# Experts by units of up to 128 gathered rows, with every fourth output product in plain fp32

## The chip, the cores and the metric

One core of one Trainium2 chip runs the whole program. The metric is the device time of one execution in microseconds; a profiled execution adds a trace, whose span runs from the first to the last instruction.

## The reference

A stack of layers in float32 on 512 tokens of width 1,024. Two of them (layers 0 and 1 below) end in a mixture of experts, and only that part is touched:

```python
def moe_ffn(h, w_router, b_router, w_gate, w_up, w_down):
    scores = jax.nn.sigmoid((h @ w_router).astype(jnp.float32))
    biased = scores + b_router.astype(jnp.float32)
    grouped = biased.reshape(n_tok, N_GROUPS, EXPERTS_PER_GROUP)
    ...  # best group of 4 by the sum of its two best, then its two best experts
    wts = wts / jnp.sum(wts, axis=-1, keepdims=True)
    hid = jax.nn.silu(jnp.einsum('td,edf->tef', h, w_gate)) * jnp.einsum('td,edf->tef', h, w_up)
    hid = hid * gate[:, :, None].astype(hid.dtype)
    return jnp.einsum('tef,efd->td', hid, w_down)
```

There are 16 experts in 4 groups of 4; a token picks one group, and in it two experts. An expert has 1,024 x 256 gate and up weights and 256 x 1,024 down weights. Ahead of it stands a layer norm with a scale and a shift (h), behind it `ALPHA * x + gate * y` and the next norm.

## The kernel before

Large products are made in parts: an fp32 operand is split into a rounded high part (float32r, a cast on ScalarE) and the remainder (a subtract on VectorE), and TensorE takes three products, high by high, high by low and low by high. All engines have programs of their own, held together by semaphores; each stage of the program is a block at whose end the engines meet. TensorE, VectorE, ScalarE and GpSimd take instructions in the order written; SP issues the weight loads in the order written, each behind the wait for its buffer.

For the experts there are four stages a layer. `layer_norm` (L1056) makes h with features on the partitions and the router's logits, 32 small products per half (L1087). `route` (L2074) turns h to tokens on partitions (L2104), computes the groups, counts and places on VectorE, and gathers: the tokens are sorted by group into 7 blocks of 128 slots by products with a permutation matrix (L2124, 128 matmuls of 448 columns), and the gates likewise (L2130). `expert_products` (L2276) runs over 28 pairs of a block and one of its group's four experts: 24 matmuls of 512 columns for gate and up (L2300 to L2302), sigmoid on ScalarE (L2356), two products on VectorE (L2382, L2385), two transposes (L2308), the split of the hidden (L2361, L2390), and 12 matmuls for the output (L2324 to L2326), which accumulate in PSUM over the four experts of a block. Each pair loads three weight pieces of 1 MB into a ring of 6 (L2404); ScalarE casts each (L2345), VectorE subtracts (L2370, in place of the raw piece). After each block the sums are split again (L2350, L2375). `scatter_tokens` (L2411) multiplies by the turned permutation (L2421, 112 matmuls), and VectorE adds to x (L2456, L2458), while GpSimd sums the chunks for the next norm (L1049, L1053).

TensorE takes the pairs in a fixed, interleaved order, ahead by half a unit so that the hidden of one pair is made under the products of the next:

```python
        for n in range(N):
            if n + 1 < N:
                gate_up(n + 1, 0)
            turn(n)
            if n + 1 < N:
                gate_up(n + 1, 1)
            down(n)
```

Elsewhere, linear layers run the same three products (L146 to L148, with L471 and L481 for the split), and the next stage opens with a norm's mean in plain fp32 (L235, L236, then L136). L735 is a load of 1 MB that GpSimd issues in other stages.

Of the kernel before, what the change touches and what calls it, by code (L numbers as in the profile page):

```python
# [14 lines left out]
P = 128  # L15
# [15 lines left out]
SLOTS = 7  # L31
MOE_RING = 6
MOE_HI = 4
# [1022 lines left out]
def layer_norm(K, name, total, gain, bias, modulate, logits=False):  # L1056
# [7 lines left out]
    sq = lambda c: K.scr[:, c * S:(c + 1) * S]  # L1064
    inverse = K.scr_q[0:ST, 0:P]
    shift = K.cols[:, 0:DC]
    by_gpsimd = (1, 3, 5)

    def pe_(pe):
# [14 lines left out]
        for c in range(DC if logits else 0):  # L1084
            pe.wait_ge(*((made.sem, made.at(c // 2 + 1)) if c % 2 else (made_s.sem, made_s.at(c // 2 + 1))))
            for t in range(ST):
                ins = pe.matmul(K.ps[:, t, 0:16], K.h(c)[:, t * P:(t + 1) * P], K.wr[:, c, :], start=(c == 0), stop=(c == DC - 1))  # L1087

    def v_(v):
# [7 lines left out]
        for c in range(DC):  # L1097
            v.scalar_tensor_tensor(out=K.x(c), in0=K.x(c), scalar=gain[:, c:c + 1], in1=K.ps[:, 6, :], op0=ALU.mult,
                                   op1=ALU.mult).then_inc(norm.up(), 1)
            if modulate and c % 2 == 1:  # L1100
# [3 lines left out]
                v.tensor_scalar(K.h(c), K.x(c), modulate[0][:, c:c + 1], shift[:, c:c + 1], ALU.mult, ALU.add).then_inc(made.up(), 1)  # L1104

    def s_(s):
        for c in range(DC):
# [3 lines left out]
            s.activation(sq(c % 4), K.x(c), ACT.Square).then_inc(sqr.up(), 1)  # L1111
        s.wait_ge(summed.sem, summed.at(DC))
        s.activation(inverse, K.ps[0:ST, 4, 0:P], ACT.Sqrt, bias=K.eps(LN_EPS)[0:ST, :]).then_inc(sd.up(), 1)
        if modulate:
            s.wait_ge(shifted.sem, shifted.at(2))
        for c in range(DC):
            s.wait_ge(norm.sem, norm.at(c + 1))
            if modulate and c % 2 == 0:
                s.activation(K.h(c), K.x(c), ACT.Identity, scale=modulate[0][:, c:c + 1], bias=shift[:, c:c + 1]).then_inc(made_s.up(), 1)
                s.wait_ge(made_s.sem, made_s.at(c // 2 + 1))  # L1120
            if c not in by_gpsimd:
                if modulate and c % 2 == 1:
                    s.wait_ge(made.sem, made.at(c // 2 + 1))
                s.activation(K.x(c), K.x(c), ACT.Identity, bias=bias[:, c:c + 1]).then_inc(K.sig("s_step").up(), 1)

    def g_(g):
        if modulate:
            g.tensor_tensor(shift, bias, modulate[0], ALU.mult).then_inc(shifted.up(), 1)
            g.wait_ge(shifted.sem, shifted.at(1))
            g.tensor_tensor(shift, shift, modulate[1], ALU.add).then_inc(shifted.up(), 1)  # L1130
        for c in by_gpsimd:
            if modulate:
                g.wait_ge(made.sem, made.at(c // 2 + 1))
            else:
# [939 lines left out]
def route(K, hT, Pm, Pm_t, const, group_of, w_src, moe):  # L2074

    sg, st = K.sig("router_sigmoid"), K.sig("v_step")
    turned, raw, hi_ready, lo_ready = K.sig("h_turned"), K.sig("h_copied"), K.sig("h_token_hi"), K.sig("h_token_lo")
    onehot_ready, counted, placed = K.sig("groups_ready"), K.sig("groups_counted"), K.sig("slots_ready")
    perm, spread, gates, gathered_gates = (K.sig(n) for n in ("permutation", "slots_spread", "gates_ready", "gates_gathered"))
    got_hi, got_lo, out_hi, out_lo = (K.sig(n) for n in ("gathered_hi", "gathered_lo", "gathered_hi_out", "gathered_lo_out"))  # L2080
    chosen = K.sig("block_groups")
    at = P + SLOTS * P
    strict, iota, slot_no, block_no = const[:, 0:P], const[:, P:at], const[:, at:at + SLOTS], const[:, at + SLOTS:at + 2 * SLOTS]
    G4 = [P, 4 * ST, 4]
    big = 1.0e30
    buf = lambda i: K.scr[:, i * 64:(i + 1) * 64]
    g4 = lambda i: buf(i).rearrange("p (g e) -> p g e", e=4)
    small = lambda i: K.scr[:, 1024 + i * 16:1024 + (i + 1) * 16]
    t4 = lambda i: small(i).rearrange("p (t g) -> p t g", g=4)
    m4 = K.scr[:, 1280:1284]  # L2090
    cum, tot, pre = (K.scr[:, 1312 + 16 * i:1328 + 16 * i] for i in range(3))
    count, blocks, first, pos = (K.scr[:, 1376 + 4 * i:1380 + 4 * i] for i in range(4))
    chosen_f = K.scr[:, 1408:1408 + SLOTS]
    tok = lambda buf, t, d0, n: buf[:, t * D + d0:t * D + d0 + n]
    HALF = SLOTS * P // 2
    gathers = [(half, d) for half in range(2) for d in range(DC)]

    def pe_(pe):
        for n in range(2 * ST):
            t, half = n // 2, n % 2  # L2100
            if n >= 4:
                pe.wait_ge(raw.sem, raw.at(n - 3))
            for c in range(4):
                ins = pe.transpose(K.ps[:, 4 + n % 4, c * P:(c + 1) * P], K.h(4 * half + c)[:, t * P:(t + 1) * P],  # L2104
                                   K.ident[:, :])
            ins.then_inc(turned.up(), 1)
        pe.wait_ge(onehot_ready.sem, onehot_ready.at(1))
        pe.matmul(K.ps[:, 3, 0:16], strict, small(1), start=True, stop=True)
        pe.matmul(K.ps[:, 3, 16:32], K.ones[:, :], small(1), start=True, stop=True).then_inc(counted.up(), 1)
        pe.wait_ge(placed.sem, placed.at(1))  # L2110
        for t in range(ST):
            ins = pe.matmul(K.ps[:, 2, t * P:(t + 1) * P], pos[:, t:t + 1].to_broadcast([P, P]), K.ident[:, :],
                            start=True, stop=True)
        ins.then_inc(spread.up(), 1)
        pe.wait_ge(perm.sem, perm.at(ST))
        pe.wait_ge(hi_ready.sem, hi_ready.at(2 * ST))
        pe.wait_ge(lo_ready.sem, lo_ready.at(2 * ST))
        for n, (half, d) in enumerate(gathers):
            slots = slice(half * HALF, (half + 1) * HALF)
            for part, bank, ready, out in ((K.t1r, 0, got_hi, out_hi), (K.t2r, 4, got_lo, out_lo)):  # L2120
                if n >= 2:
                    pe.wait_ge(out.sem, out.at(n - 1))
                for t in range(ST):
                    ins = pe.matmul(K.ps[:, bank + n % 2, 0:HALF], tok(part, t, d * P, P), Pm[:, t, slots],  # L2124
                                    start=(t == 0), stop=(t == ST - 1))
                ins.then_inc(ready.up(), 1)
        pe.wait_ge(gates.sem, gates.at(1))
        for b in range(SLOTS):
            for t in range(ST):
                ins = pe.matmul(K.ps[:, 3, 32 + 16 * b:48 + 16 * b], Pm[:, t, b * P:(b + 1) * P].bitcast(F32),  # L2130
                                buf(0)[:, t * 16:(t + 1) * 16], start=(t == 0), stop=(t == ST - 1))
        ins.then_inc(gathered_gates.up(), 1)

    def s_(s):
# [1788 lines left out]
```

## Time and profile before

| | us |
|---|---|
| median of 3 runs | 3400.13 (3390.85 to 3403.4) |
| span of the profiled execution | 3393.1 |
| TensorE matmul busy | 3118.5 (92%) |
| VectorE busy | 2229.8 (66%) |
| ScalarE busy | 1341.7 (40%) |
| GpSimd busy | 749.7 (22%) |

The profiled execution has no time of its own beside its span; the median of the runs is 7 us above that. PE is TensorE's matmul, PEld its weight load, DVE VectorE, ACT ScalarE, POOL GpSimd, SP SyncE. Matmuls are pipelined: one's duration is longer than the step to the next. PEclk is the granted clock of TensorE, where 1.00 is 2.4 GHz and 0.50 is 1.2 GHz. The busy shares are means over stages with different limits, so the stretches below are cut by stage.

### The profile page before, as it was taken

Reading aid. Unit: us, or ns where it says so; the run is one execution under the profiler, and the core shown is the slowest. Engines: PE = TensorE matmul, PEld = TensorE weight load, DVE = VectorE, ACT = ScalarE, POOL = GpSimd, SP = SyncE. Lnnn points to the kernel's source line nnn. Section 1 sums busy time; section 2 is a strip of 40 time slices with the busy share of each in tenths; the row PEclk is TensorE's granted clock in tenths of the full one; section 3 lists DMA queues with packets and bytes.
Section 4 is the critical chain, followed back from the end, with each engine's and each line's share of the span. In section 5 each row is a group of like instructions: output and inputs, shape, how many; then the busy total and the mean of one; then the engine's idle time right before and its main releaser. Section 6 shows DMA issues by size and latency. Waiting matters only on the chain. (4 is left out here: it accounts for less than half of the span.)

```text
span 3393.1 us, 47466 instructions
## 1 busy us (share of the span) xinstructions
PE 3118.5 (92%) x19158; PEld 2528.9 (75%) x19158; DVE 2229.8 (66%) x3348; ACT 1341.7 (40%) x1913; POOL 749.7 (22%) x679
## 2 busy tenths in 40 slices
PE   8986888999999688999899798899999998999999
PEld 7883667887785567888686587777888887777887
DVE  6888756996787765799564674554533695755424
ACT  2234634774322643677322322232222436622322
POOL 0227511001134722000350241211000246410000
PEclk8996888999998888899999898999999998999999
DMA  7740003995552000799122000022222222222222
GB/s 279 265 169 16 1 19 151 373 374 203 176 179 75 1 23 38 276 375 353 62 87 81 14 4 2 2 81 87 87 99 100 87 89 71 72 87 87 99 91 83
DMA packets 62282, 408.81 MB, mean 120 GB/s; under 512 B 7664, under 2 KB 9328, under 8 KB 14960
## 3 DMA queue, kind: packets, MB, share of 16 engines
q1 hardware_dynamic: 56304, 363.84, 29.6%
q0 software_dynamic: 5760, 41.95, 3.5%
q8 instruction: 152, 2.49, 0.3%
q14 instruction: 66, 0.54, 0.1%
HBM read 396.31 MB, written 2.10 MB: 117 GB/s over the span
## 5 line engine op out<-in xcount | busy, mean ns | idle before, releaser
L146 PE MATMUL ps<-t_part,weight_hi 128*128 128x512 f32 x2024 | 802.6, 397 | 18.5 <-DVE scr_part L519 13.2
L148 PE MATMUL ps<-t_part,ring_lo 128*128 128x512 f32 x2024 | 792.9, 392 | 0.0
L471 ACT CAST weight_hi<-ring 128x2048 fp32r<-128x2048 f32 x140 | 267.3, 1909 | 742.1 <-PE ps L148 742.1
L147 PE MATMUL ps<-scr_part,weight_hi 128*128 128x512 f32 x1384 | 544.3, 393 | 0.0
L481 DVE TENSOR_TENSOR ring_lo<-ring,weight_hi 128x2048 fp32r<-128x2048 f32 x140 | 334.6, 2390 | 280.2 <-ACT weight_hi L471 280.1
L146 PEld LDWEIGHTS ps<-t_part,weight_hi 128*128 128x128 f32 x2024 | 383.6, 190 | 101.9 <-issue 14.9
L148 PEld LDWEIGHTS ps<-t_part,ring_lo 128*128 128x128 f32 x2024 | 383.4, 189 | 81.0
L147 PEld LDWEIGHTS ps<-scr_part,weight_hi 128*128 128x128 f32 x1384 | 263.8, 191 | 57.5 <-issue 3.3
L147 PE MATMUL ps<-big_part,weight_hi 128*128 128x512 f32 x768 | 300.6, 391 | 0.0
L147 PEld LDWEIGHTS ps<-big_part,weight_hi 128*128 128x128 f32 x768 | 145.3, 189 | 30.2
L1049 POOL TENSOR_TENSOR h<-x 128x512 f32<-128x512 f32 x4 | 9.1, 2279 | 649.7 <-DVE x L2458 649.7
L190 POOL TENSOR_TENSOR big<-big 128x512 f32<-128x512 f32 x28 | 53.1, 1897 | 433.3 <-ACT big L183 431.1
L700 DVE SCALAR_TENSOR_TENSOR big<-t,c_act,big 128x256 f32<-128x256 f32 x252 | 141.9, 563 | 9.0
L3599 DVE SCALAR_TENSOR_TENSOR big<-ps,rstd 128x512 f32<-128x512 f32 x64 | 44.1, 689 | 146.5 <-PE ps L148 146.3
L146 PE MATMUL ps<-weight_hi,t_part 128*128 128x256 f32 x384 | 110.5, 288 | 1.7 <-DVE ring_lo L481 1.7
L147 PE MATMUL ps<-ring_lo,t_part 128*128 128x256 f32 x384 | 109.3, 285 | 0.0
L148 PE MATMUL ps<-weight_hi,scr_part 128*128 128x256 f32 x384 | 109.2, 284 | 0.0
L2607 ACT COPY big<-ps 128x512 f32<-128x512 f32 x36 | 21.2, 588 | 205.0 <-PE ps L148 204.9
L2370 DVE TENSOR_TENSOR t_part<-t,weight_hi 128x2048 fp32r<-128x2048 f32 x42 | 95.9, 2283 | 0.0
L2370 DVE TENSOR_TENSOR ring_lo<-ring,weight_hi 128x2048 fp32r<-128x2048 f32 x42 | 95.7, 2283 | 0.0
L2300 PE MATMUL ps<-weight_hi,big_part 128*128 128x512 f32 x232 | 93.0, 401 | 0.0
L2301 PE MATMUL ps<-ring_lo,big_part 128*128 128x512 f32 x232 | 91.8, 396 | 0.0
(699 smaller groups left out, 6972.6 us busy)
## 6 DMA issues: line engine op xcount, KB each, us to landing
ring<-in_w_moe SPq DMA_DIRECT2D x84, 1024.0 KB, 5.1
t<-in_w_moe SPq DMA_DIRECT2D x84, 1024.0 KB, 5.1
ring<-in_w SPq DMA_DIRECT2D x64, 1024.0 KB, 4.9
t<-in_w_ada POOLq DMA_DIRECT2D x40, 1024.0 KB, 6.0
ring<-in_w_in SPq DMA_DIRECT2D x32, 1024.0 KB, 7.0
ring<-in_even_in SPq DMA_DIRECT2D x15, 1024.0 KB, 4.9
ring<-in_qkv SPq DMA_DIRECT2D x12, 1024.0 KB, 4.9
ring<-in_w_out SPq DMA_DIRECT2D x8, 1024.0 KB, 4.8
```

The costliest lines, as they stand in the source:

```text
L146: pe.matmul(bank, w_hi, x_hi, start=first, stop=False)
L147: pe.matmul(bank, w_hi, x_lo, start=False, stop=False)
L148: return pe.matmul(bank, w_lo, x_hi, start=False, stop=last)
L190: g.tensor_tensor(self.spare(0), self.spare(0), self.spare(c), ALU.add).then_inc(self.added.up(), 1)
L471: s.copy(K.w_hi[:, g % 2, :], K.ring[:, g % NSLOT, :]).then_inc(self.w_hi.up(), 1)
L481: v.tensor_tensor(K.ring_lo[:, g % NSLOT, :], K.ring[:, g % NSLOT, :], K.w_hi[:, g % 2, :].bitcast(F32), ALU.subtract).then_inc(self.w_lo. ...
L700: ins = v.scalar_tensor_tensor(out=part, in0=w[:, k, :], scalar=K.c_act[:, k:k + 1], in1=part, op0=ALU.mult, op1=ALU.add)
L2300: pe.matmul(products(n), h_hi, hi[:, kk, :], start=(k == 0), stop=False)
L2301: pe.matmul(products(n), h_hi, lo[:, kk, :], start=False, stop=False)
L2370: v.tensor_tensor(moe.slot(s)[1], moe.slot(s)[0], moe.hi(s).bitcast(F32), ALU.subtract).then_inc(w_lo.up(), 1)
L2607: return s.copy(big(2 * j + i), ps)
L3599: v.scalar_tensor_tensor(out=o, in0=ps, scalar=0.0, in1=K.rstd[:, :], op0=ALU.max, op1=ALU.mult).then_inc(st.up(), 1)
```

## The change

The four stages `layer_norm` (the one ahead of the experts), `route`, `expert_products` and `scatter_tokens` become one stage. Work is cut into 23 units: each of the 16 experts takes up to 128 of its own rows (a row is one token under one of its two choices), and 7 more units are there for experts with more than 128 rows; all 23 are computed always. The output of every token is the sum of two rows, which stand apart until the end.

* h by tokens is stored to HBM (4 stores), and each unit gathers its rows from there by an indirect DMA of GpSimd, three units ahead. The indices are tables built on VectorE and TensorE; slots without a token point outside and are skipped.
* Gathered rows are turned on TensorE (8 transposes a unit) and split (2 casts on ScalarE, 2 subtracts on VectorE).
* Gate, up and down are as before, but the output of a unit no longer accumulates with others: ScalarE scales it by the gate and copies it out, and GpSimd scatters it to HBM by row.
* In units 3, 7, 11, 15 and 19 (`DIRECT`) the output product is taken in plain fp32 from the raw weight piece and the unsplit hidden: 4 matmuls instead of 12, without the cast and the subtract of that piece and without the hidden's remainder.
* The first 16 units' weights do not depend on the routing; nine pieces are loaded at the stage's start. The ring has 9 raw pieces and 6 high parts instead of 6 and 4.
* At the end SP loads the stored rows back in four loads of 1 MB, TensorE adds each token's two rows by products with the identity (64 of 128 columns), ScalarE weighs and VectorE adds to x.
* TensorE's report that a down piece is used is a separate instruction behind a wait for its own last product.

The core of the diff:

```diff
-SLOTS = 7
-MOE_RING = 6
-MOE_HI = 4
+N_EXPERTS = 16
+OVER = 7
+UNITS = N_EXPERTS + OVER
+NOWHERE = 5000
+MOE_RING = 9
+MOE_HI = 6
+DIRECT = tuple(range(3, UNITS, 4))
...
+    def wait_for_weight(self, pe, s):
+        if s in self.split:
+            pe.wait_ge(self.w_lo.sem, self.w_lo.at(self.ordinal(s) + 1))
+        else:
+            pe.wait_ge(*self.loaded_at(s))
...
+    def s(self, s, between):
+        K = self.K
+        s.wait_ge(self.logits.sem, self.logits.at(1))
+        s.copy(self.by_expert_sb, K.ps[0:N_EXPERTS, 0, :]).then_inc(self.by_expert.up(), 1)
+        for n in range(2):
+            self.copy_h(s, n)
+        s.wait_ge(self.by_token.sem, self.by_token.at(1))
+        s.activation(self.scores, K.ps[:, 1, 0:64], ACT.Sigmoid).then_inc(self.scored.up(), 1)
+        for n in range(2, 2 * ST):
+            self.copy_h(s, n)
+            if n == 3:
+                between(s, 1)
+        for n in range(2, 5):
+            between(s, n)
...
+    def v(self, v, between):
...
+        between(v, 0)
+        between(v, 1)
+        v.wait_ge(self.scored.sem, self.scored.at(1))
...
+        v.scalar_tensor_tensor(out=self.to_scatter, in0=found, scalar=-1.0, in1=ids, op0=ALU.add,
+                               op1=ALU.add).then_inc(self.indexed.up(), 1)
+        between(v, 2)
+        v.wait_ge(self.gates_tabled.sem, self.gates_tabled.at(1))
+        v.tensor_copy(K.g_cols[:, 0:UNITS], K.ps[:, 1, 0:UNITS]).then_inc(self.gates.up(), 1)
+        between(v, 3)
+        between(v, 4)
...
+        def turn_rows(n):
+            pe.wait_ge(gathered[n % 3].sem, gathered[n % 3].at(16 * (n // 3 + 1)))
+            for half in range(2):
+                if n >= 1:
+                    pe.wait_ge(x_lo.sem, x_lo.at(2 * (n - 1) + half + 1))
+                for c in range(4):
+                    ins = pe.transpose(K.ps[:, 6 + half, c * P:(c + 1) * P], rows(n)[:, (4 * half + c) * P:(4 * half + c + 1) * P],
+                                       K.ident[:, :])
+                ins.then_inc(x_turned.up(), 1)
...
         def down(n):
...
+            for half in range(2):
+                if n >= 1:
+                    pe.wait_ge(y_out.sem, y_out.at(2 * n - 1 + half))
+                cols, bank = slice(half * S, (half + 1) * S), K.ps[:, 4 + half, :]
+                for f in range(2):
+                    if n in moe.direct:
+                        raw = moe.raw(s).rearrange("p (f d) -> p f d", f=2)
+                        ins = pe.matmul(bank, hidden(n)[:, f * P:(f + 1) * P], raw[:, f, cols], start=(f == 0), stop=(f == 1))
+                        continue
...
+                if half == 1:
+                    pe.wait_ge(y_ready.sem, y_ready.n)
+                    pe.nop().then_inc(used.up(), 1)
...
+        for n in range(UNITS):
+            s.wait_ge(used.sem, used.at(moe.index[n, 1] + 1))
+            s.activation(sg, products(n)[:, 0:256], ACT.Sigmoid).then_inc(sg_ready.up(), 1)
+            moe.split_hi(s, 3 * n + 5)
+            if n >= 1:
+                out(n - 1)
+            s.wait_ge(turned.sem, turned.at(n + 1))
+            s.copy(hidden(n) if n in moe.direct else hidT(n, 0), turn_bank(n)).then_inc(t_hi.up(), 1)
+            moe.split_hi(s, 3 * n + 6)
+            if n + 2 < UNITS:
+                rows_hi(n + 2)
+            moe.split_hi(s, 3 * n + 7)
...
+            moe.split_lo(v, 3 * n + 5)
+            if n not in moe.direct:
+                v.wait_ge(t_hi.sem, t_hi.at(n + 1))
+                v.tensor_tensor(hidT(n, 1), turn_bank(n), hidT(n, 0).bitcast(F32), ALU.subtract).then_inc(t_lo.up(), 1)
+            moe.split_lo(v, 3 * n + 6)
+            if n + 2 < UNITS:
+                rows_lo(n + 2)
+            moe.split_lo(v, 3 * n + 7)
...
+        for n in range(UNITS):
+            if n + 3 < UNITS:
+                gather(n + 3)
+            g.wait_ge(y_out.sem, y_out.at(2 * n + 2))
+            g.indirect_dma_start(out=y_rows[:, :], out_offset=bass.IndirectOffsetOnAxis(ap=route.to_scatter[:, n:n + 1], axis=0),
+                                 in_=y(n), in_offset=None, bounds_check=2 * S + UNITS - 1,
+                                 oob_is_err=False).then_inc(scattered[n % 2].up(16), 16)
...
+        of_all = y_rows[0:2 * S, :].rearrange("(n p) d -> p n d", p=P)
+        sp.wait_ge(used.sem, used.at(len(moe.steps)))
+        for q in range(4):
+            sp.dma_start(joined_rows[:, q], of_all[:, :, q * 2 * P:(q + 1) * 2 * P]).then_inc(moe.loaded(q).up(16), 16)
```

`between` casts (ScalarE) or subtracts (VectorE) the first five weight pieces, `rows_hi` and `rows_lo` split a unit's turned rows, and `out(n)` is the scaled copy of a unit's two output halves, which for n of 2 and more waits for the scatter of unit n - 2.

## Rows read from the trace of the kernel before

**Rows 1.** Stage windows: start:end, length, busy by engine (instructions), clock, DMA share, GB/s.
```profile
499.00:513.00 14.00, 13.84 (x64) 13.73 (x64) 6.01 (x10) 5.96 (x9) 3.12 (x3) 0.50 0.00 0
513.00:570.20 57.20, 42.97 (x229) 40.15 (x229) 35.38 (x83) 22.16 (x37) 9.84 (x8) 0.80 0.18 69
570.20:809.50 239.30, 238.29 (x1064) 195.14 (x1064) 224.30 (x179) 178.58 (x150) 0.00 (x0) 0.99 0.97 366
809.50:840.80 31.30, 27.26 (x112) 22.09 (x112) 12.83 (x18) 1.07 (x2) 7.74 (x6) 0.95 0.00 1
1307.30:1381.30 74.00, 58.87 (x292) 55.54 (x292) 41.40 (x93) 28.06 (x45) 12.97 (x11) 0.73 0.14 54
1381.30:1620.40 239.10, 238.05 (x1064) 195.58 (x1064) 224.29 (x179) 178.07 (x150) 0.00 (x0) 0.99 0.97 366
1620.40:1650.10 29.70, 25.67 (x112) 20.95 (x112) 12.83 (x18) 1.07 (x2) 7.74 (x6) 1.00 0.00 1
```

**Rows 2.** Timeline, layer 0: start, us, engine line operation, idle before and releaser.
```profile
499.08 13.84 PE L1087 MATMUL ps<-wr,h 128*128 128x16 f32 x64 [1.75 <-ACT h L1119]
570.19 0.80 PE L2300 MATMUL ps<-scr_part,big_part 128*128 128x512 f32 x1 [5.11 <-DVE ring_lo L2370]
```

**Rows 3.** Groups by line and shape: busy us, mean ns of one, idle before.
```profile
L2370 DVE TENSOR_TENSOR t_part<-t,weight_hi 128x2048 fp32r<-128x2048 f32 x42 | 95.9, 2283 | 0.0
L2345 ACT CAST weight_hi<-t 128x2048 fp32r<-128x2048 f32 x42 | 80.6, 1919 | 11.0 <-DMA t<-in_w_moe 6.0 <-PE ps L2302 4.9
L2390 DVE TENSOR_TENSOR scr_part<-ps,scr_part 128x256 fp32r<-128x256 f32 x56 | 23.6, 421 | 15.4 <-ACT scr_part L2361 15.1
L2361 ACT CAST scr_part<-ps 128x256 fp32r<-128x256 f32 x56 | 20.9, 373 | 42.6 <-PE ps L2308 41.8
L2375 DVE TENSOR_TENSOR big_part<-ps,big_part 128x512 fp32r<-128x512 f32 x28 | 18.0, 684 | 7.8 <-ACT big_part L2350 7.6
L2350 ACT CAST big_part<-ps 128x512 fp32r<-128x512 f32 x28 | 15.0, 590 | 11.5 <-PE ps L2326 11.4
```

**Rows 4.** Timeline of TensorE in the last pairs of layer 1's products.
```profile
1601.92 0.38 PE L2308 MATMUL ps<-ident,scr 128*128 128x128 f32 x2
1610.32 0.38 PE L2308 MATMUL ps<-ident,scr 128*128 128x128 f32 x2
...
1613.29 0.39 PE L2324 MATMUL ps<-weight_hi,scr_part 128*128 128x512 f32 x1
...
1615.78 0.40 PE L2326 MATMUL ps<-weight_hi,scr_part 128*128 128x512 f32 x1
```

**Rows 5.** Timeline of plain fp32 products of 512 columns, after layer 0.
```profile
841.79 1.02 PE L236 MATMUL ps<-x,mean_d 128*128 128x512 f32 x2
842.65 1.02 PE L136 MATMUL ps<-tri,mean_d 128*128 128x512 f32 x2
```

**Rows 6.** Timeline of small operations in layer 0's routing.
```profile
528.71 1.65 PE L2112 MATMUL ps<-ident,scr 128*128 128x128 f32 x6 [8.47 <-DVE scr L2204]
531.08 0.21 DVE L2160 TENSOR_REDUCE scr<-scr 128x16 f32<-128x64 f32 x1
...
535.15 0.22 DVE L2218 TENSOR_TENSOR scr<-scr 128x64 f32<-128x64 f32 x1
```

**Rows 7.** Timeline of VectorE and GpSimd in layer 0's output projection.
```profile
451.88 2.29 DVE L481 TENSOR_TENSOR ring_lo<-ring,weight_hi 128x2048 fp32r<-128x2048 f32 x1
452.04 3.27 POOL L1049 TENSOR_TENSOR h<-x 128x512 f32<-128x512 f32 x1 [27.47 <-DVE x L2458]
456.84 1.29 POOL L1053 TENSOR_TENSOR h<-h,x 128x512 f32<-128x512 f32 x1 [1.53 <-DVE x L2458]
```

**Rows 8.** DMA issues: GpSimd's instruction (ns min/median/max), then KB each and us to landing.
```profile
L735 POOL DMA_DIRECT2D t<-in_w_ada x40: 527/528/722, 40.0 to 974.0; - x40
...
t<-in_w_ada POOLq DMA_DIRECT2D x40, 1024.0 KB, 6.0
t<-in_p SPq DMA_DIRECT2D x2, 512.0 KB, 4.0
```

More of the change, by code:

```diff
@@ L1067, in layer_norm @@
     by_gpsimd = (1, 3, 5)
+    scale, offset = modulate
     def pe_(pe):
@@ new lines, in v @@
+        do(v.tensor_scalar(turns, ranks, float(P), None, ALU.is_ge))
+        for k in range(2, ST):
+            do(v.scalar_tensor_tensor(out=turns, in0=ranks, scalar=float(k * P), in1=turns, op0=ALU.is_ge, op1=ALU.add))
+        do(v.tensor_tensor(start, a[:, 7:23], c["rest"], ALU.add))
+        do(v.tensor_tensor(per_expert(unit), per_expert(turns), start.unsqueeze(1).to_broadcast([P, ST, 16]), ALU.add))
+        do(v.scalar_tensor_tensor(out=unit, in0=turns, scalar=0.0, in1=unit, op0=ALU.is_gt, op1=ALU.mult))
@@ new lines, in v @@
+        do(v.tensor_tensor(per_expert(unit), per_expert(unit), c["expert"].unsqueeze(1).to_broadcast([P, ST, 16]), ALU.add))
+        do(v.scalar_tensor_tensor(out=pos, in0=turns, scalar=-float(P), in1=ranks, op0=ALU.mult, op1=ALU.add))
+        do(chosen(unit, units))
+        do(chosen(pos, rows_at))
+        do(v.tensor_tensor(self.rows, c["iota"].unsqueeze(1).to_broadcast([P, 8, P]),
+                           rows_at.unsqueeze(2).to_broadcast([P, 8, P]), ALU.is_equal))
+        do(v.tensor_tensor(of_units, c["unit"].unsqueeze(1).to_broadcast([P, 8, UNITS]),
+                           units.unsqueeze(2).to_broadcast([P, 8, UNITS]), ALU.is_equal))
@@ L2286, in expert_products @@
+    hidden = lambda n: K.H[:, 6 * S + 256 * (n % 2):6 * S + 256 * (n % 2) + 256]
     products = lambda n: K.ps[:, n % 2, :]
     turn_bank = lambda n: K.ps[:, 2 + n % 2, 0:256]
[L2288 to L2296 removed]
+    rows = lambda n: K.H[:, n % 3 * D:(n % 3 + 1) * D]
@@ L2297, in gate_up @@
             for kk in range(4):
-                k = 4 * part + kk
-                h_hi, h_lo = (h[:, k, b * P:(b + 1) * P] for h in hT)
+                k = 4 * which + kk
+                h_hi, h_lo = (part(n, i)[:, k * P:(k + 1) * P] for i in range(2))
                 pe.matmul(products(n), h_hi, hi[:, kk, :], start=(k == 0), stop=False)
@@ new lines, in v_, with rows_lo @@
+    def v_(v):
+        norm_v(v)
+        route.v(v, moe.split_lo)
+        def rows_lo(n):
+            for half in range(2):
+                v.wait_ge(x_hi.sem, x_hi.at(2 * n + half + 1))
+                cols = slice(half * S, (half + 1) * S)
+                v.tensor_tensor(part(n, 1)[:, cols], K.ps[:, 6 + half, :], part(n, 0)[:, cols].bitcast(F32),
+                                ALU.subtract).then_inc(x_lo.up(), 1)
+        rows_lo(0)
+        rows_lo(1)
+        for n in range(UNITS):
```

627 lines of the change are left out of this document (325 added, 302 removed).

## The prediction

> **What bounds the kernel now.** I cut each of the two expert layers at its first router product, its first gate product, its last down product and the first TensorE instruction of the next stage, and read these in the stage windows and in the order of time [rows 1, 2]. In layer 0 the router and the gathering take 570.2 − 499.1 = 71.1 us, the products 239.3, the scattering 31.4; in layer 1 it is 74.0, 239.1 and 29.7. Together 684.6 of 3393.1 us, and only these move.
>
> In the products TensorE is busy 238.3 of 239.3 us at granted clock 0.99, VectorE 224.3, ScalarE 178.6, and the DMA engines 0.97 at 366 GB/s: TensorE ends last, but VectorE and DMA stand 6% and 3% behind it, so whatever the change adds to them can become the bound. In the routing no engine is full: the clock is 0.50 in the 14 us of the router product, and the rest is a chain. The scattering is 112 matmuls.
>
> **The product loop.** Before: 28 pairs a layer; after: 23 units. Eleven matmul steps of 512 columns take 15.78 − 13.29 = 2.49 us, 0.226 each, and one pair to the next 1610.32 − 1601.92 = 8.40 [rows 4]. 36 × 0.226 is 8.14, so the pair's two transposes cost 0.26, 0.13 each. A unit keeps these and adds 8 transposes of its gathered rows, 1.04: 9.44. A direct unit replaces 12 matmuls (2.72) by 4 in plain fp32, each recorded as two halves; one such product takes 842.65 − 841.79 = 0.86 [rows 5], so 3.44, and the unit 10.16: on TensorE the direct form costs 0.72. There are five direct units (3, 7, 11, 15, 19). New too is that TensorE waits at each unit's end for its own last product before it reports the piece as used. No row shows such a wait; a matmul's 0.39 stands against its step of 0.226, so it is at least 0.16 each, and with the weight load uncovered perhaps 0.6; I take 0.3. Sum: 23 × 8.40 + 21 × 1.04 (two are turned ahead of the loop) + 5 × 0.72 + 23 × 0.3 = 193.2 + 21.8 + 3.6 + 6.9 = 225.5, and 3 to 4 for the half-rate start and the uncovered last unit: 229 against 239. **Gain 10 a layer**, 3 to 14 by the wait's bounds.
>
> VectorE per unit [rows 3]: three subtracts of 2.28, two hidden products and one remainder of 0.42, two row remainders of 0.68: 9.47; a direct unit drops a subtract and the remainder: 6.77. ScalarE: three casts of 1.92, two of about 0.37, two row casts and two outputs of 0.59: 8.9, direct 6.9. By the unit TensorE needs 9.74 plain and 10.46 direct, 9.9 on average, VectorE 8.9, ScalarE 8.4. So TensorE still ends last, but in plain units by 0.3 only, and there is a loop through all three: cast of the hidden 0.37, cast of the next weights 1.92, subtract 2.28, row remainders 1.37, subtract 2.28, hidden products 0.84, transposes 0.26, with hand-overs some 9.7. The direct units give it 2.3 us back in every four. I count it as covered; if not, rival 2.
>
> DMA: 69 pieces of 1.05 MB a layer instead of 84; nine are loaded ahead of the loop, so 60 × 1.05 = 63 MB remain, and 1,024 rows of 4 KB each way, 8.4 MB. The reference's router on these inputs gives each expert 29 to 91 rows, so the seven extra units move next to no rows, though they load and multiply. The nine pieces load under the norm and the router product, where the DMA now stands at 0 GB/s [rows 1]. At 366 / 0.97 = 377 GB/s this is 190 us under 229: covered.
>
> **The start.** The norm, the router and the rest become one stage. From the first router product: logits now 8 fp32 products of 512 columns, 6.9 at full and 13.8 at half clock; the clock before was 0.50 [rows 1], so 9 (the last input comes at 6). Copy, four transposes, two more copies and the sigmoid with its table: 3.2. Then a detail of the order: VectorE has the subtract of the second weight piece ahead of the router's chain, and ScalarE casts that piece only after two more copies of h: 0.65 × 2 + 1.92 + 2.28, 5.6 on the path. Then 24 small VectorE operations at (535.15 − 531.08) / 16 = 0.254 [rows 6]: 6.1; 16 halves of small fp32 products at about 0.25 [rows 6] 4; 19 small operations and one of 1,024 columns, 6.6; 16 halves again, 4; 4 operations, 1. That is 39.6. The first gather follows, but beside it VectorE does three more subtracts and small work, 7.6, before the first row remainders of 1.4, which the second unit's transposes (0.8) wait for: 49.5 to the first product against 71.1 and 74.0. **Gain 22 and 24**, between 14 (clock at half all through) and 32. What goes: 128 gathering matmuls (27 us), the gate products (7), three stage changes. A gather may take up to some 5.5 us there unseen; a plain 1 MB load from GpSimd's queue lands in 6.0 [rows 8].
>
> **The tail.** After the last product: output 0.7, scatter 1 to 3 and its landing some 2, then four loads of 1 MB in rows of 1 KB. 512 KB in 1 KB rows landed in 4.0 us [rows 8]; if half of that is latency, 4 us a load and 2 more for the first. Each feeds 32 halves of products with the identity, at 0.13 to 0.25 [rows 4, 6] 4 to 8 us. So 5 + 6 + 4 × 4 to 4 × 8 at worst, less one, plus 1.5: 25 to 40 us, against 31.4 and 29.7. I take 31: **no gain**. The loads of the next stage's first weights now queue behind these four on SP's queue; they are needed 8 us into that stage and come 9 us after the fourth, covered unless the tail ends early. The hold-up of SP at the store of h delays no piece: the nine are issued ahead of it.
>
> **GpSimd, the unknown.** It does nothing in the products now; it gets 46 indirect transfers a layer, and no row shows one. Its plain issue takes 0.53 [rows 8]. A scatter of unit n−1 and the gather of unit n+3 are queued in that order, so the gather waits for the output of n−1. From the transposes of a unit's rows to its output 9 us pass, then X for scatter issue, gather issue and landing, and the next such transposes are two units on: the period is at least (9 + X) / 2. It binds from X = 10.9. By plain rows X is 2 × 0.53 + 6.0 = 7.1; if each issue took 3 it is 12. I take it as covered.
>
> Against that stands a row: a GpSimd add that takes 1.29 alone took 3.27 when it started 0.16 after a VectorE subtract of 2.29 [rows 7]; it ended 1.14 after the subtract did. The Trainium skill, SBUF — State Buffer, section "SBUF: two separate sides", has the rule: VectorE and GpSimd share a port pair, and a VectorE operation with two SBUF inputs holds it against a GpSimd operation that reads SBUF, for its whole length. The trace agrees by that row. By it each transfer's index read could wait out a subtract, and X would be 7.1 + 2 × 2.28 = 11.7, a period of 10.3 and 9 us a layer. The skill's GPSIMD Engine Reference, section "Performance pitfalls for Q7 kernels", prices single reads, one per gather index, at about 102 cycles each; an estimate from it, 128 × 102 / 1.2 GHz, is 11 us a transfer, which would make rival 1 certain.
>
> **Sum.** Layer 0: 22 + 10 + 0; layer 1: 24 + 10 − 1. 65 us off. The profiled span is 3393.1; the runs shown go from 3390.9 to 3403.4 with a median of 3400.1, 7 above the span, and I take the median: **3335 us**.
>
> **Rivals.**
> 1. GpSimd sets the pace (slower). Price: (period − 9.9) × 20 units a layer. Break-even where that eats 32: period 11.5, X = 14, an issue of 4 us each. At 6 us, X is 18 and the period 13.5: 72 a layer lost, net 80, 3480. For: the row of 3.27, subtracts fill 6.85 of 9.9 us. Against: the plain issue, 0.53. Chance 0.17.
> 2. The loop through ScalarE and VectorE does not fit (10.6 a unit): 16 a layer back, 3367. For: VectorE at 97% in plain units. Against: the direct units' slack, and VectorE's 94% now, beside a TensorE that does not wait. Chance 0.2; a tail of 40 or a start at half clock gives the same place. With both, 3390, no change: 0.1.
> 3. The direct products do not relieve anything, as TensorE is the bound and pays 0.72 for each: 2 × 3.6 is 7 us, inside the forecast.
> 4. The start is shorter (clock up, 32 us) and the tail 25: 3295. Chance 0.13.
>
> The forecast, 3315 to 3352, gets 0.4. The range takes in cases 2 to 4 and the nearer part of 1: 3290 to 3420. A measurement of this kernel tells 0.5%, 17 us, from no change: faster (under 3383) 0.4 + 0.2 + 0.13 = 0.73, same 0.10, slower 0.17.
>
> **What would show it.** In the after profile: first gate product 49 us after the first router product; unit to unit 9.7 plain, 10.5 direct; TensorE without waits on row transfers in the loop; GpSimd's issues under 4 us; 31 us from last down product to the next stage. TensorE idle ahead of the row transposes would show rival 1, ahead of the hidden's transposes or the gate products rival 2. What I have least ground for is the length of an indirect transfer.

## The result, and the profile after

The changed kernel takes 3376.05 us (3369.55 to 3386.1, 4 runs) against 3399.21 (3390.85 to 3403.4, 4 runs) of the kernel before on the same chip: ratio 0.9938, 95% interval 0.9913 to 0.9963. It is faster by 23 us, where 65 were forecast. The profiled span is 3380.0 us, 13 below that of before; the two stages together take 666.2 us instead of 684.6, 18.4 less.

The same cuts as in [rows 1], in the stage windows of after (start:end, length, busy by engine, clock, DMA share, GB/s):

```profile
495.10:543.50 48.40, 26.92 (x116) 18.88 (x117) 33.04 (x85) 20.78 (x26) 10.53 (x7) 0.64 0.37 143
543.50:797.20 253.70, 231.97 (x1024) 179.60 (x1022) 184.43 (x167) 171.06 (x194) 70.35 (x41) 0.96 0.77 279
797.20:829.40 32.20, 17.29 (x129) 17.07 (x128) 8.86 (x8) 6.18 (x9) 8.58 (x7) 0.78 0.65 229
1296.40:1345.30 48.90, 27.27 (x117) 18.88 (x117) 33.01 (x85) 20.78 (x26) 10.59 (x7) 0.64 0.36 140
1345.30:1595.90 250.60, 228.27 (x1024) 176.24 (x1022) 184.08 (x167) 171.25 (x194) 71.36 (x41) 0.97 0.79 283
1595.90:1628.30 32.40, 17.20 (x130) 17.01 (x129) 8.86 (x8) 6.18 (x9) 8.62 (x8) 0.83 0.64 227
```

Start and tail came as forecast (49.5 and 31). The loop did not: 253.7 and 250.6 us, above the 239.3 and 239.1 of before and far above the forecast 229. TensorE, busy 238.3 of 239.3 us before, now stands idle for 22 us of layer 0's loop, at a mean clock of 0.96, and the DMA share has fallen from 0.97 to 0.77.

Where it stands is plain from the starts of the units' hidden transposes (L2410). In layer 0 they lie 9.85 us apart for a plain unit and 10.59 for a direct one, except four times, each at a plain unit: 14.16, 14.81, 16.59 and 16.87 (one more plain unit takes 10.31). TensorE's timeline at the second of these, and ahead of it GpSimd's and VectorE's (start, us, engine line operation, idle before and releaser):

```profile
607.12 0.38 PE L2410 MATMUL ps<-ident,t 128*128 128x128 f32 x2
610.78 1.97 PE L2390 MATMUL ps<-ident,h 128*128 128x128 f32 x8 [3.28 <-DMA h<-h_rows,scr_q]
612.40 0.78 PE L2402 MATMUL ps<-big_part,t_part 128*128 128x512 f32 x1
```
```profile
596.07 2.78 POOL L2557 DMA_INDIRECT y_rows<-t,scr_q  x1 [8.52 <-ACT t L2481]
599.15 1.02 POOL L2543 DMA_INDIRECT h<-h_rows,scr_q  x1 [0.30 <-issue]
```
```profile
595.68 2.28 DVE L2140 TENSOR_TENSOR ring_lo<-ring,big_part 128x2048 fp32r<-128x2048 f32 x1
```

TensorE waits 3.28 us for gathered rows, at the other three 2.49, 4.26 and 3.97. The path that ends there begins when ScalarE has written a unit's output: the scatter's issue takes 2.78, 0.30 goes by, and the gather, issued at 599.15, has its rows at 610.78, 11.63 later. So X of the prediction is 610.78 − 596.07 = 14.7 us. Less the wait, 14.7 − 3.28 = 11.4 is what the order allows; the stalls at 656.86 and 703.47 (X of 15.7 and 15.4) give 11.4 too, the first, at 575.37 (X of 13.2), 10.7.

The wait is not all. The windows around this stall, same columns:

```profile
597.00:607.50 10.50, 10.19 (x50) 8.01 (x48) 8.99 (x9) 8.19 (x9) 3.72 (x3) 1.00 0.96 323
607.50:610.80 3.30, 0.02 (x1) 0.02 (x1) 2.46 (x3) 2.17 (x2) 2.97 (x2) 0.95 1.01 411
610.80:613.80 3.00, 3.00 (x11) 2.74 (x12) 2.36 (x3) 1.60 (x3) 0.00 (x0) 0.50 0.68 261
613.80:620.00 6.20, 5.90 (x26) 4.59 (x25) 5.00 (x5) 4.78 (x5) 0.00 (x0) 0.99 0.58 204
```

For 3 us behind the idle stretch the granted clock is 0.50, 1.2 GHz, and the eight transposes take 1.97 us instead of 1.04. Behind the two longest waits it lasts longer: the products' steps are 0.43 us until 661.6 and 709.5, 4.8 and 6.0 us after the waits end. The four waits of layer 0 sum to 14.0 us, the excess of the four units over 9.85 to 23.0: the half clock adds about 9. In layer 1 five waits of 1.85 to 4.57 us stand out, and the clock does not fall behind each: it is 0.50 behind that of 4.57, but 1.00 behind those of 1.93 and 2.50.

The two transfers' instructions (ns min/median/max) and, behind each, its time to landing, both over the loop of layer 0 (563 to 760 us):

```profile
L2543 POOL DMA_INDIRECT h<-h_rows,scr_q x18: 1020/1022/3129, 565.3 to 758.8; - x18
DMA to landing us min/median/max: 3.4/8.0/12.5
L2557 POOL DMA_INDIRECT y_rows<-t,scr_q x18: 1152/2779/2817, 562.2 to 755.7; - x18
DMA to landing us min/median/max: 4.6/7.6/11.9
```

Against [rows 3], the groups of the split and of the row transposes (busy us, mean ns):

```profile
L2140 DVE TENSOR_TENSOR scr_rounded<-scr,big_part 128x2048 fp32r<-128x2048 f32 x62 | 142.2, 2293 | 60.4 <-ACT big_part L2134 60.3
L2134 ACT CAST big_part<-scr 128x2048 fp32r<-128x2048 f32 x62 | 118.5, 1917 | 0.0
L2390 PE MATMUL ps<-ident,h 128*128 128x128 f32 x368 | 56.4, 304 | 38.5 <-DMA h<-h_rows,scr_q 37.3 <-DVE t_part L2513 1.3
```

The split costs per piece what it did; TensorE's row transposes carry 37 us of idle time in both layers, 8.2 of them in the two starts, ahead of the loops.

### The profile page after: what moved, and what is told of

Its sections match the earlier page's. It is cut to its first block and busy times, and to the rows that moved or that the text cites. A ratio compares the mean times of both kernels' runs of the same rounds, so it can differ in the third digit from the quotient of the medians.

```text
span 3380.0 us, 46651 instructions
## 1 busy us (share of the span) xinstructions
PE 3029.4 (90%) x18754; PEld 2419.3 (72%) x18754; DVE 2126.1 (63%) x3290; ACT 1326.6 (39%) x1979; POOL 888.2 (26%) x755
## 5 line engine op out<-in xcount | busy, mean ns | idle before, releaser
L150 PE MATMUL ps<-t_part,weight_hi 128*128 128x512 f32 x2024 | 801.8, 396 | 17.7 <-DVE scr_part L523 13.2
L485 DVE TENSOR_TENSOR ring_lo<-ring,weight_hi 128x2048 fp32r<-128x2048 f32 x140 | 335.2, 2394 | 279.8 <-ACT weight_hi L475 279.8
L2557 POOL DMA_INDIRECT y_rows<-t,scr_q x46 | 98.5, 2141 | 354.8 <-ACT t L2481 354.8
L2140 DVE TENSOR_TENSOR scr_rounded<-scr,big_part 128x2048 fp32r<-128x2048 f32 x62 | 142.2, 2293 | 60.4 <-ACT big_part L2134 60.3
L2402 PE MATMUL ps<-big_part,t_part 128*128 128x512 f32 x368 | 156.2, 424 | 12.8 <-PE ps L2433 9.8
L2404 PE MATMUL ps<-big_part,t_part 128*128 128x512 f32 x368 | 147.3, 400 | 0.0
L2134 ACT CAST big_part<-scr 128x2048 fp32r<-128x2048 f32 x62 | 118.5, 1917 | 0.0
L2402 PEld LDWEIGHTS ps<-big_part,t_part 128*128 128x128 f32 x368 | 72.1, 196 | 45.9 <-issue 33.3
```

The costliest lines, as they stand in the source:

```text
L150: pe.matmul(bank, w_hi, x_hi, start=first, stop=False)
L485: v.tensor_tensor(K.ring_lo[:, g % NSLOT, :], K.ring[:, g % NSLOT, :], K.w_hi[:, g % 2, :].bitcast(F32), ALU.subtract).then_inc(self.w_lo. ...
L2134: s_.copy(self.hi(s), self.raw(s)).then_inc(self.w_hi.up(), 1)
L2140: v.tensor_tensor(self.lo(s), self.raw(s), self.hi(s).bitcast(F32), ALU.subtract).then_inc(self.w_lo.up(), 1)
L2402: pe.matmul(products(n), h_hi, hi[:, kk, :], start=(k == 0), stop=False)
L2404: ins = pe.matmul(products(n), h_lo, hi[:, kk, :], start=False, stop=(k == DC - 1))
```

## The experiments

Theory A: X, the path from a unit's output through GpSimd's queue to the rows gathered behind it, is longer than the order allows. Its rivals (among them that the direct units, or the hand-overs between ScalarE and VectorE, set the pace) stand in the expectations with their numbers.

**Gathers one unit earlier.**

```diff
-        for n in range(3):
+        for n in range(4):
             gather(n)
 ...
-            if n + 3 < UNITS:
-                gather(n + 3)
+            if n + 4 < UNITS:
+                gather(n + 4)
```

> Theory A (late gathers): in the changed kernel the gather of unit n+3 is queued on GpSimd behind the scatter of unit n-1, and 14.7 us pass from that unit's output to the landed rows; every fourth unit TensorE waits 2.5 to 4.3 us for them and then runs 2 to 3 us longer at half clock. Issued one unit earlier (four ahead, the same three buffers, ahead of the wait for the unit's own output) the rows have some 10 us more. Then layer 0's loop falls from 253.7 to 230.3, which is what its units take without the four long ones' excess, and the time from 3376 to about 3332. Theory C (the DMA engines are full: 14.5 MB in four units is 38.5 us of 40.1): the waits only move to the weight pieces, the loop stays over 245 and the time over 3360.

3342.93 us (3339.56 to 3351.77, 4 runs), ratio 0.9834 (0.9801 to 0.9867). The loops in the stage windows, then the gathers' landing:

```profile
551.50:781.90 230.40, 222.86 (x1024) 173.02 (x1022) 182.83 (x167) 169.94 (x194) 82.25 (x41) 1.00 0.85 307
1329.40:1560.20 230.80, 223.08 (x1024) 173.12 (x1022) 182.76 (x167) 169.94 (x195) 73.78 (x41) 0.99 0.84 307
...
DMA to landing us min/median/max: 4.6/10.7/11.7
```

No row transpose in the loops waits, though the gathers land later than before, and the clock is back at 1.00. Theory A holds: a longer path with one unit (9.85 us) more of room costs nothing. 230.4 is within 1.5 us of the forecast 229.

**No direct products,** with the gathers three ahead as in the change.

```diff
-DIRECT = tuple(range(3, UNITS, 4))
+DIRECT = ()
```

> No unit takes its output product in plain fp32, all else as in the changed kernel. Theory A: the late gathers are no matter of the direct units; the long units stay, perhaps elsewhere, and the loop of layer 0 is 245 to 252, the time 3365 to 3375. Theory D (the direct units, 0.7 longer on TensorE and followed by a longer landing, make the long units): the loop is about 227 and the time 3325. Theory E (VectorE and ScalarE do not keep up without the direct units' relief): plain units of 10.2 or more, with TensorE waiting for the hidden or for a subtract, loop 250 or more, time 3375 to 3400.

3377.1 us (3363.43 to 3389.18, 6 runs), ratio 0.9926 (0.9897 to 0.9955): like the change itself. Layer 0's loop:

```profile
547.90:795.10 247.20, 225.65 (x1044) 180.81 (x1042) 196.49 (x177) 179.90 (x199) 82.80 (x41) 0.97 0.80 286
```

Layer 1's takes 251.1. Plain units take 9.84, and the stalls are there still, now mostly at every third unit. The direct form is neither their cause nor their cure. Why the path is longest at every fourth unit with it, and at every third without, is not shown.

**Both together.**

> Gathers one unit earlier and no direct unit. If TensorE is the bound and the direct form only costs it 0.72 a unit, the loop of layer 0 is 230.3 - 3.6 = 226.7 and the time 7 below the run with earlier gathers alone, about 3325. If the loop through ScalarE and VectorE binds (some 9.7 by the sum of the prediction, 10.6 in its second rival), units are 10.2 or longer, the loop 235 or more, and the direct units are worth their price: time 3340 or more.

3330.66 us (3328.98 to 3335.51, 4 runs), ratio 0.9806 (0.9773 to 0.984):

```profile
546.00:772.70 226.70, 219.16 (x1044) 176.73 (x1042) 195.23 (x177) 178.20 (x199) 98.01 (x41) 0.99 0.86 312
1317.80:1544.30 226.50, 218.96 (x1044) 176.62 (x1042) 195.18 (x177) 178.18 (x199) 98.11 (x41) 1.00 0.84 313
```

All units take 9.85. In TensorE's timeline the eight row transposes take 0.79 from step to step:

```profile
595.00 1.03 PE L2390 MATMUL ps<-ident,h 128*128 128x128 f32 x8
595.79 0.48 PE L2402 MATMUL ps<-big_part,t_part 128*128 128x512 f32 x1
```

Five direct units cost 230.4 − 226.7 = 3.7 us a layer and relieve nothing.

**Without the weights' subtracts.**

```diff
-        v.tensor_tensor(self.lo(s), self.raw(s), self.hi(s).bitcast(F32), ALU.subtract).then_inc(self.w_lo.up(), 1)
+        v.tensor_tensor(self.lo(s)[:, 0:8], self.raw(s)[:, 0:8], self.hi(s)[:, 0:8].bitcast(F32),
+                        ALU.subtract).then_inc(self.w_lo.up(), 1)
```

The products read the high part where they would read the remainder.

> The subtract that makes each weight piece's remainder is cut to 8 of 2,048 columns, and the products take the high part in the remainder's place; the queues, loads and gathers are as in the changed kernel. Theory B (VectorE's subtracts hold the port against GpSimd's index reads): the scatter's issue, now 2.8 in most units, is 1.0 to 1.2 in all, 1.7 less before each gather, and with that the waits of 2.5 to 4.3 fall to 1 or 2, the loop to 240. Theory A with the landing as the main part (11 to 12 us of the 14.7, behind weight pieces): the issue gets shorter but the landing stays at 10 or more in the long units and the loop at 246 to 252.

3345.55 us in one run. Loops 236.1 and 242.9, TensorE's waits for rows 0.4 to 2.6 us. The gather's and the scatter's instructions, and the gather's landing:

```profile
L2544 POOL DMA_INDIRECT h<-h_rows,scr_q x19: 1017/1022/1026, 566.0 to 750.8; - x19
DMA to landing us min/median/max: 4.7/9.4/11.7
...
L2558 POOL DMA_INDIRECT y_rows<-t,scr_q x19: 995/1006/1014, 564.7 to 749.5; - x19
```

An issue takes 1.0 us alone; the other 1.77 of a scatter's 2.78 is VectorE's subtract in front of it. By the Trainium skill, SBUF — State Buffer, section "SBUF: two separate sides", a VectorE operation with two SBUF inputs shuts a GpSimd operation that reads SBUF out of the shared port until it ends; the trace agrees, 2.78 against 1.01. But at worst X is still 1.0 + 0.3 + 11.7 = 13.0 in layer 0, above 11.4, so stalls remain: the landing is the larger part.

**The gather ahead of the scatter.** It waits for the same output as in the change, so it starts no unit earlier.

```diff
+        gather(3)
         for n in range(UNITS):
-            if n + 3 < UNITS:
-                gather(n + 3)
             g.wait_ge(y_out.sem, y_out.at(2 * n + 2))
+            if n + 4 < UNITS:
+                gather(n + 4)
             g.indirect_dma_start(out=y_rows[:, :], ...
```

> The changed kernel with the two transfers of a unit exchanged on GpSimd's queue: after the wait for the unit's rows the gather of unit n+4 is issued first, then the scatter of unit n. The gather starts no unit earlier than in the changed kernel (its wait is the same); only the scatter ahead of it is gone. Theory A (the path from a unit's rows to the rows gathered four units on is too long: issue of the scatter 2.78 us, issue of the gather 1.02 us, landing 11.6 us at the stalls): the gather now takes the place beside VectorE's subtract, so its own issue grows to about 2.8 us, and the path gets shorter by about 1.3 us; if the landing stays at 11 to 12 us, the four waits of layer 0 (2.49, 3.28, 4.26, 3.97 us) shrink to about 1 to 3 us and the loop takes 244 to 250 us. Theory B (the scatter's own bytes, queued ahead of the gather's, hold the gather up): its landing falls to 8 us or less, the waits vanish, and the loop takes about 230 us.

3344.41 us in one run; loops 230.5 and 230.8, no unit more than 0.4 us late.

```profile
551.60:782.10 230.50, 222.94 (x1024) 172.99 (x1022) 182.75 (x167) 169.98 (x194) 84.80 (x41) 1.00 0.85 307
...
L2543 POOL DMA_INDIRECT h<-h_rows,scr_q x19: 1783/2822/2894, 570.3 to 749.6; - x19
...
DMA to landing us min/median/max: 3.7/9.6/10.6
```

Neither theory had it whole. Now the gather pays the wait for the subtract, and it lands in up to 10.6 us (10.8 in layer 1), not in 8; but X is that landing alone, which is counted from the start of the issue, 10.8 at most against the allowed 11.4. Theory B has its part: counted from the end of its issue, the gather of layer 0's loop lands after a median of 7.3 us, and after 9.0 in the run with gathers a unit earlier, where the scatter's rows stand ahead of it at the same 307 GB/s. The exchange of two lines gives all that a gather a unit earlier gives.

**Half the bytes.** Every weight piece after the ninth is loaded by half; the cast and the subtract take that half twice.

```diff
+            cols = slice(0, 8 * BC if s < MOE_RING else 4 * BC)
-            sp.dma_start(moe.raw(s), w[expert, which]).then_inc(moe.loaded(s).up(16), 16)
+            sp.dma_start(moe.raw(s)[:, cols], w[expert, which][..., cols]).then_inc(moe.loaded(s).up(16), 16)
```

> The version with gathers three ahead and no direct products (loop 247.2 and 251.1 us), with every weight piece after the first nine loaded by half only: 0.5 MB instead of 1 MB in each load. ScalarE and VectorE still work as long (they cast and subtract the loaded half twice), TensorE too, and GpSimd's queue is as it was, so only the bytes that stand ahead of a gather are halved. The products take the loaded half for both halves, so this is not the reference's output. Theory (a gather lands after 8 to 12 us because of the weight pieces ahead of it in the DMA engines): its landing falls from a median of 7.8 and a maximum of 11.4 us to 6 us or less throughout, the path of issue and landing to about 10 us, TensorE's waits for gathered rows vanish and the loop takes about 227 us. Rival (an indirect transfer of 128 rows of 4 KB lands as late whatever else is loaded): median and maximum as before, waits of 1.5 to 4 us every third unit, loop about 247 us.

3332.6 us in one run, against 3401.53 of the kernel before. Loops 226.3 and 226.8 against 247.2 and 251.1, all units 9.84 to 9.92. Layer 0's loop, the gather, then the scatter:

```profile
545.70:772.00 226.30, 218.75 (x1044) 176.75 (x1042) 198.88 (x237) 183.61 (x260) 56.43 (x41) 1.00 0.57 174
...
L2552 POOL DMA_INDIRECT h<-h_rows,scr_q x19: 1020/1025/1029, 567.4 to 743.7; - x19
DMA to landing us min/median/max: 2.5/4.8/7.9
...
L2566 POOL DMA_INDIRECT y_rows<-t,scr_q x20: 1653/1665/2756, 564.4 to 751.6; - x20
```

The landing falls from a median of 7.8 to 4.8: with half of the bytes beside it gone, a gather takes 3.0 us less. The maximum, 7.9, is above the 6 expected. A side effect: the scatter's issue is 1.67, not 2.78, where the subtract is now two of 1.22, and GpSimd seems to get in between. X is at most 1.7 + 0.3 + 7.9 = 9.9.

That a gather's own rows are not what takes the time shows in after too. By the prediction's count of rows, the gathers of units 16 to 19 have next to nothing to fetch, and they still take 6.9 to 8.5 us, against a median of 8.0 over the loop (the weight stream runs beside them, and scatters with rows stand ahead of them):

```profile
L2543 POOL DMA_INDIRECT h<-h_rows,scr_q x4: 1021/1023/1024, 701.8 to 738.3; - x4
DMA to landing us min/median/max: 6.9/7.1/8.5
```

**TensorE's wait for its own last product,** taken out of the version with gathers four ahead and no direct products.

```diff
-                ins.then_inc(y_ready.up(), 1)
-                if half == 1:
-                    pe.wait_ge(y_ready.sem, y_ready.n)
-                    pe.nop().then_inc(used.up(), 1)
+                ins.then_inc((used if half == 1 else y_ready).up(), 1)
 ...
-                s.wait_ge(y_ready.sem, y_ready.at(2 * n + half + 1))
+                s.wait_ge(*((used.sem, used.at(moe.index[n, 2] + 1)) if half else (y_ready.sem, y_ready.at(n + 1))))
```

> The version with gathers four ahead and no direct products, and without TensorE's wait for its own last product at a unit's end: the last down product raises the count that the wait guarded. TensorE theory (TensorE alone sets the unit): 9.85 less the 0.30 that the wait is put down for, 9.55 us a unit, loop 226.7 - 23 x 0.30 = 219.8 us, both layers together about 3330.7 - 14 = 3317 us. Rival (the hand-overs between ScalarE and VectorE need about 9.7 us a unit, and so bind as soon as TensorE gets shorter): units stay at 9.7 us or more, the loop gains 3.5 us at most, time 3324 us or above.

3310.94 us (3306.42 to 3317.1, 4 runs), ratio 0.974 (0.9715 to 0.9764). Units 9.30, loops 215.3 and 215.3:

```profile
547.90:763.20 215.30, 213.73 (x1044) 177.95 (x1042) 194.84 (x177) 178.98 (x199) 104.84 (x41) 1.00 0.87 329
```

The wait cost 9.85 − 9.30 = 0.55 us a unit, not the 0.30 of idle time that the trace of after puts down to it:

```profile
603.58 0.39 PE L2433 MATMUL ps<-big_part,t_part 128*128 128x512 f32 x1
604.27 0.47 PE L2402 MATMUL ps<-big_part,t_part 128*128 128x512 f32 x1 [0.30 <-PE ps L2433]
```

From the unit's last product to the next one 0.69 us pass there, where a step takes 0.23 elsewhere: 0.46 of the 0.55. The hand-overs between ScalarE and VectorE do not bind at 9.7.

**The same with direct units.**

> The same removal of TensorE's wait, with gathers four ahead and every fourth unit direct. TensorE theory: 9.55 us for a plain unit and 10.3 for a direct one, loop 230.5 - 6.9 = 223.6 us, 3.7 us a layer behind the version without direct units, time about 3329 us. Rival (the hand-overs between ScalarE and VectorE bind at 9.7 us): the direct units, which leave VectorE and ScalarE two weight pieces of work less, give it time to catch up, and this version is as fast as the one without direct units or faster.

3308.62 us (3306.23 to 3325.51, 5 runs), ratio 0.9723 (0.97 to 0.9745). Units 9.28 and 10.02, loops 218.4 and 218.3: 3 us a layer longer, as TensorE's sum has it. The whole times do not tell the two apart.

**The second piece's subtract behind the router's chain,** in the version with gathers four ahead and no direct products.

```diff
         between(v, 0)
-        between(v, 1)
         v.wait_ge(self.scored.sem, self.scored.at(1))
 ...
+        between(v, 1)
         between(v, 2)
```

> The version with gathers four ahead and no direct products, with VectorE's subtract of the second weight piece moved from ahead of the router's chain to behind it. The prediction's term (this subtract lies on the path of the router by 5.6 us): the stage's start falls from 48.7 us by up to 5.6, of which the subtract's own 2.3 comes back behind the chain, so to about 45.5 us, about 6 us less in both layers, time about 3324 us. Rival (the subtract is hidden in a wait for the scores, or the later piece then holds up the first unit): start within 1 us of 48.7, or what it gains is lost in the first units, time 3329 to 3333 us.

3323.58 us (3319.41 to 3329.28, 4 runs), ratio 0.9777 (0.9753 to 0.9801). Starts 44.5 and 44.3, loops 227.2 and 227.4. VectorE's timeline without the move, then with it (router products begin at 497.2 and 498.1):

```profile
511.91 2.29 DVE L2140 TENSOR_TENSOR scr_rounded<-scr,big_part 128x2048 fp32r<-128x2048 f32 x1 [5.58 <-ACT big_part L2134]
514.12 0.22 DVE L2283 TENSOR_TENSOR t<-t,br 128x64 f32<-128x64 f32 x1
```
```profile
509.99 0.22 DVE L2282 TENSOR_TENSOR t<-t,br 128x64 f32<-128x64 f32 x1 [2.78 <-ACT t L2231]
```

The chain begins 11.9 us after the router products instead of 16.9, 5.0 earlier; 4.2 of it reach the first product.

**All of it, without and with direct units.**

> Gathers four ahead, no direct products, no wait of TensorE for its own last product, and the second weight piece's subtract behind the router's chain, all together. If the parts add up: start 44.5 us, loop 215.3 us with units of 9.30, so 4.2 us less a layer than the version without the moved subtract, time about 3311 - 8 = 3303 us. Rival (at units of 9.30 us the DMA queues or VectorE have no room for the later piece): units longer than 9.4 us or a wait in the first units, time 3307 us or more.

> The same with every fourth unit direct. By the traces (loop 218.4 against 215.3 us) the direct units cost 3.1 us a layer, so about 3303 + 6 = 3309 us. Rival (the direct units give back what they cost, as the medians of the pair without the moved subtract have it, 3308.6 against 3310.9 us): same time as the version without direct units, within 3 us.

3310.27 us (3298.15 to 3319.59, 5 runs), ratio 0.9731 (0.9707 to 0.9755), and 3311.32 (3306.62 to 3318.59, 5 runs), ratio 0.9743 (0.9725 to 0.9761). Neither is told apart from the version that only lost TensorE's wait. The two stages tell more than the whole time:

| version | loops | both stages | rest of the span |
|---|---|---|---|
| before | 239.3, 239.1 | 684.6 | 2708.5 |
| after | 253.7, 250.6 | 666.2 | 2713.8 |
| gathers four ahead | 230.4, 230.8 | 622.8 | 2727.2 |
| four ahead, none direct | 226.7, 226.5 | 614.8 | 2712.4 |
| four ahead, none direct, subtract moved | 227.2, 227.4 | 608.0 | 2709.6 |
| four ahead, none direct, no self-wait | 215.3, 215.3 | 590.1 | 2714.5 |
| all, none direct | 216.7, 215.2 | 584.7 | 2725.4 |
| all, direct | 218.8, 218.8 | 589.4 | 2720.1 |

The rest of the program is the same in all rows and still differs by 19 us from profile to profile, which covers the 5 to 8 us that the last parts bring; whether something there gives them back stays open. In the stages the last step brings 5.4 us where 8.4 were expected. Of the 3.0 missing, 1.4 are in layer 0's loop (216.7 against 215.3): at units of 9.3 us the weight loads come late. Another 1.7 are in layer 0's tail (32.5 against 30.9), whose cause is open. ScalarE's casts in that loop:

```profile
661.36 1.91 ACT L2134 CAST big_part<-big 128x2048 fp32r<-128x2048 f32 x1 [0.83 <-DMA big<-in_w_moe]
664.30 1.91 ACT L2134 CAST big_part<-big 128x2048 fp32r<-128x2048 f32 x1 [0.74 <-DMA big<-in_w_moe]
...
671.46 1.92 ACT L2134 CAST big_part<-ring 128x2048 fp32r<-128x2048 f32 x1 [0.59 <-DMA ring<-in_w_moe]
```

The units there take up to 10.09, and up to 9.72 without the moved subtract. With direct units, whose 10.02 leave the loads more time, no unit is late; that is worth less than the 3 us that they cost.

## Why the prediction was wrong

**The step that failed** is the product loop, and in it the term of GpSimd: "By plain rows X is 2 × 0.53 + 6.0 = 7.1 ... I take it as covered." X was 13.2 to 15.7 at layer 0's four stalls; at the second it is 14.7: 2.78 for the scatter's issue, 0.30, and 11.6 from the gather's issue to its landing. (A landing is counted from the start of the issue, so the forecast 7.1 holds one issue of 0.53 twice; that is small beside the error.) The form of the bound was right: it was to bind from X = 10.9, and the trace gives 11.4. The size came from the wrong row. The 6.0 us of [rows 8] is a load of another stage; here the gather runs beside SP's weight loads, which keep the DMA engines at 0.96 before the stall, and behind the scatter's rows; with half of the weights' bytes its median was 4.8. The estimate counted DMA's 190 us in the loop as "covered" by throughput, and overlooked that a full queue is latency for whoever needs one small transfer in time.

**Rival 1** is what happened, at another price. It had the sign (slower loop) and the place (TensorE idle ahead of the row transposes), but it put the cause in the issue, 4 us each, and counted every unit. Issues stay at 1.0 to 3.1 us, and only four units of layer 0 and five of layer 1 stall heavily. So the loop lost 253.7 − 230.4 = 23 us in layer 0 and 20 in layer 1, two thirds of the forecast gain of 65. Nor did the forecast know that a stall can cost more than its wait, 23.0 for 14.0 in layer 0, by the half clock behind it. That 3376 lies inside the range is luck: it stands beside the price of rival 2 (3367), whose cause did not come.

**The port.** The prediction's second sum for X, 7.1 + 2 × 2.28 = 11.7, lay at the limit of 11.4 even with a landing of 6.0; it was given and then set aside, and should have been the warning. The rule behind it (the Trainium skill, SBUF — State Buffer, section "SBUF: two separate sides") is borne out for the issue: 1.0 us alone, 2.78 beside a subtract. The estimate from the Trainium skill's GPSIMD Engine Reference, section "Performance pitfalls for Q7 kernels", 11 us a transfer for reads of single indices, is not: the runs show 1.0 us for the issue of 128 indices.

**What held.** The start: 49.5 forecast, 48.4 and 48.9 measured, and its odd term, 5.6 us for a subtract on the router's path, was 5.0 at the chain. Its last 10 us are of the forecast size by another path: not VectorE's subtracts but the first gather held TensorE up, by 4.05 us (issued at 533.7, 2.52 for the issue, landed after 5.5), where up to 5.5 were to pass unseen. The tail: 31 against 32.2 and 32.4; its bounds of 25 to 40 do not come out of the terms that stand beside them, which give 27.5 to 43.5, or 24.5 to 36.5 if one of the four steps is left out. Units: 9.74 forecast, 9.85 measured; 10.46 and 10.59. The first is a pair of errors that nearly cancel: the self-wait is 0.55 and not 0.3, within its bounds of 0.16 to 0.6, and the bare unit 9.30 and not 9.44. The eight transposes take 0.79 and not 1.04 from step to step, 0.25 less, of which 0.14 reach the unit. Rival 2 did not come: units run at 9.30 without direct products. Rival 3 did: a direct unit costs 0.74 where 0.72 was forecast.

Without the stalls the change is close to what the sum said: 3342.9 us against 3335, and in the two stages 684.6 − 622.8 = 61.8 us off against 65.

## What to carry to other kernels

Where work is fetched by an index a few steps ahead, take the latency from a transfer that runs beside the same full stream, add the issue of all that is queued ahead of it on its engine, and compare the path with the steps of lead; a free engine and a DMA share under one say nothing of it. A unit more of lead, or the fetch ahead of the store in the queue, cost two lines here and was worth some 33 us of the whole time, and 43 in the two stages. And a wait that ends every unit of a full TensorE is worth taking out even if the trace shows it as 0.3 us.

## What the runs showed of the hardware that was not expected

* In layer 0, stalls of 2.5 to 4.3 us are followed by 3 to 6 us at half the granted clock, which adds about two thirds of the wait again; in layer 1 the clock stays at 1.00 behind stalls of 1.9 and 2.5.
* An indirect transfer with 128 indices issues in 1.0 us, and in up to 3.1 beside a VectorE subtract of 2.28; beside a subtract cut in two of 1.22 it takes 1.67.
* A gather's landing follows the stream beside it: median 4.8 us at 174 GB/s in the loop, 10.7 at 307; with next to no rows to fetch it still takes 6.9 to 8.5 in after.
* The idle time that the trace puts down to TensorE's wait for itself (0.30) is about half of what its removal gives (0.55).
* GpSimd meets the others late at the stage's end, and TensorE stands for 6 us, against 1.84 in the kernel before (its line is the last):

```profile
824.05 1.26 POOL L1057 TENSOR_TENSOR h<-h,x 128x512 f32<-128x512 f32 x1 [0.69 <-DVE x L2534]
829.41 0.20 POOL L295 TENSOR_TENSOR cols<-vecs,mod 128x8 f32<-128x8 f32 x1 [4.10 <-POOLq L91]
```
```profile
829.43 1.19 PE L239 MATMUL ps<-h,mean_d 128*128 128x512 f32 x1 [6.01 <-PEq L91]
```
```profile
840.86 1.10 PE L235 MATMUL ps<-h,mean_d 128*128 128x512 f32 x2 [1.84 <-PEq L87]
```

GpSimd's last operation ended at 825.3, and what holds it for 4.1 us more was not tried.
